# First tile's loads, weight slab and norm, the staged x, and the split of the last tile in an eight-core layer kernel

## The edit

Start: the first tile's x goes to `hT` without gaps between its channel blocks. The first two weight slabs are loaded in halves (gate, then up); the first starts at once, the second when the third pair of x blocks has landed, the rest when the fourth has. The gains of the first norm come by a small transfer of their own, the first tile's eight blocks are multiplied by them on VectorE, and the first gate and up groups take these block by block, each group over eight blocks in turn. The first norm's squares are written as bf16 and summed over blocks and partitions by 32 matmuls of 144 columns against ones, into unused columns of PSUM that belong to the first slots. ScalarE loads its table for Ln at the beginning. The second tile's x blocks are asked for two hidden blocks later each (`XA_AFTER`), and its copy into `hT` waits for all of the first tile.

Middle: staged x of tile t waits for the residual additions `hw` of tile t-2 (which need the reloaded h), not for the merge `mm` before them; its transfers have other durations in the scheduler's model.

End: the last down projections of the last tile, before in halves of 320 columns for four of the eight output blocks, are now made for all eight blocks in one part of 400 columns and one of 240 (`ENDS`). In the first part 6 squares are added on VectorE and 2 go directly to TensorE; in the second all 8 do (`END_DIRECT`). The final gains are applied on ScalarE, and the multiplication by the norm is two VectorE operations per part, over four blocks each; GpSimd has no part in it. A part goes out in two transfers instead of four.

```diff
--- before.py
+++ after.py
@@ -68,12 +68,12 @@
 
 WAITED = (("st", "W", LT), ("st", "W", LT - 1))
 
-DIRECT = {("x", 0): 1}
+DIRECT = {}
 DIRECT.update({("W", _t): 2 for _t in range(NT)})
 
-HALVED = (4, 5, 6, 7)
-
-GAINED = (2, 3, 4)
+ENDS = [(0, 400), (400, 240)]
+
+END_DIRECT = (2, KC)
 
 
 
@@ -204,7 +204,7 @@
             self.table = self.TABLE[ev[0]]
             dur += self.LOAD
         self.end[ev] = start + dur + self.LAT[eng]
-        self.clock[eng] = start + (0.6 if eng == "sp" else dur)
+        self.clock[eng] = start + (4.8 if ev[0] == "xs" else 0.6 if eng == "sp" else dur)
         self.seq[eng].append(ev)
         for n in self.next_of.get(ev, ()):
             self.left[n] -= 1
@@ -426,7 +426,7 @@
 
 def XA_AFTER(k):
 
-    return 2 * k + 1
+    return 2 * k + 3
 
 
 def make_order():
@@ -512,37 +514,34 @@
 
     def last_part():
         q, t = LQ, LT
-        first = HALVED[0]
-        for k in range(first):
-            o.add("act", ("sq", "Y", t, k), act_us(t), [("res", q, 1, k)] + (rs_freed_by(("Y", t)) if k == 0 else []),
-                  ring="fs" if k else None, until=("sum", "Y", t, k))
-            if k:
-                o.add("dve", ("sum", "Y", t, k), dve_us(t), [("sq", "Y", t, k), ("sq", "Y", t, 0) if k == 1 else ("sum", "Y", t, k - 1)], 2)
         o.add("act", ("yld", 0), 1.5, [("silu", q, FC - 1)])
-        for h in range(2):
-            for d in HALVED:
-                o.add("pe", ("dh", d, h), pe_ns(11, t))
+        for h, (_, n) in enumerate(ENDS):
+            ns = KC - END_DIRECT[h]
+            us = n / 960.0
+            for d in range(KC):
+                o.add("pe", ("dh", d, h), 11e-3 * (n / 2.4 + 2.5), [("act", q, FC - 1)] if d == 0 and h == 0 else [])
+                if d == 0 and h == 0:
+                    o.pace["dh", 0, 0] = {("act", q, FC - 1): 9e-3 * (n / 2.4 + 2.5)}
                 o.main.append([("dh", d, h)])
-                o.add("dve", ("rh", d, h), dve_us(t) / 2, [("dh", d, h)])
-                own = d == KC - 1
-                o.add("act", ("yq", d, h), act_us(t) / 2, [("rh", d, h), ("yld", 0)], ring="fs",
-                      until=("yst", h) if own else ("ys", d, h))
-                if not own:
-                    o.add("dve", ("ys", d, h), dve_us(t) / 2, [("yq", d, h), ("sum", "Y", t, d - 1) if d == first else ("ys", d - 1, h)], 1)
-            o.add("act", ("yhi", h), act_us(t) / 2, [("ys", KC - 2, h)], ring="fs", until=("yst", h))
-            o.add("dve", ("ylo", h), dve_us(t) / 2, [("yhi", h)], 1)
-            o.add("pe", ("yst", h), pe_ns(3, t), [("ylo", h), ("yq", KC - 1, h)])
+                o.add("dve", ("rh", d, h), 0.1 + us, [("dh", d, h)])
+                free = rs_freed_by(("Y", t)) if d == 0 and ns else []
+                o.add("act", ("yq", d, h), 0.1 + 0.8 * us, [("rh", d, h), ("yld", 0)] + free,
+                      ring="fs" if d >= ns > 0 or d and ns or d == ns else None, until=("yst", h) if d >= ns else ("ys", d, h))
+                if d and d < ns:
+                    o.add("dve", ("ys", d, h), 0.1 + us, [("yq", d, h), ("yq", 0, h) if d == 1 else ("ys", d - 1, h)], 1)
+                o.add("act", ("yg", d, h), 0.1 + 0.8 * us, [("yq", d, h)], 1)
+            if ns:
+                o.add("act", ("yhi", h), 0.1 + 0.8 * us, [("ys", ns - 1, h)], ring="fs", until=("yst", h))
+                o.add("dve", ("ylo", h), 0.1 + us, [("yhi", h)], 1)
+            o.add("pe", ("yst", h), 1e-3 * ((2 if ns else 0) + KC - ns) * (n / 2.4 + 2.5),
+                  ([("ylo", h)] if ns else []) + [("yq", d, h) for d in range(ns, KC)])
+            o.pace["yst", h] = {("yq", KC - 1, h): 0.9e-3 * (KC - 1 - ns) * (n / 2.4 + 2.5)}
             o.stats.append([("yst", h)])
-            o.add("act", ("yln", h), act_us(t) / 2, [("yst", h)])
-            o.add("act", ("yex", h), act_us(t) / 2, [("yln", h)])
-            for k in range(KC):
-                if k in GAINED:
-                    o.add("act", ("yg", k, h), act_us(t) / 2, [("yq", k, h) if k in HALVED else ("sq", "Y", t, k)], 1)
-                    o.add("pool", ("yp", k, h), 0.75, [("yg", k, h), ("yex", h)])
-                else:
-                    o.add("dve", ("yf", k, h), dve_us(t) / 2, [("yex", h)], 3)
-            for c in range(4):
-                o.add("sp", ("yo", c, h), 3.3, [("yp" if k in GAINED else "yf", k, h) for k in (2 * c, 2 * c + 1)])
+            o.add("act", ("yln", h), 0.1 + 0.8 * us, [("yst", h)] + (rs_freed_by(("Y", t)) if h else []))
+            o.add("act", ("yex", h), 0.1 + 0.8 * us, [("yln", h)])
+            for c in range(2):
+                o.add("dve", ("yf", c, h), 0.1 + 4 * us, [("yex", h)] + [("yg", k, h) for k in range(4 * c, 4 * c + 4)], 3)
+                o.add("sp", ("yo", c, h), 3.3, [("yf", c, h)])
 
     def x_norm(t, q):
         prev = ("up", q, FC - 1)
@@ -554,16 +553,16 @@
             for p in range(2):
                 need = [stage_freed_by(t, p, k)]
                 if p == 0:
-                    need += [("mm", t - 2, KC - 1), ("bh1", t - 2, KC - 1)]
+                    need += [("hw", t - 2, KC - 1), ("bh1", t - 2, KC - 1)]
                 if p == 1:
                     need.append(("ln", "x", t))
-                o.add("sp", ("xs", t, p, k), 4.0, need)
+                o.add("sp", ("xs", t, p, k), 8.0 if p == 0 else 4.0, need)
         if t > 1:
             norm("x", t, lambda k: ("xs", t, 0, k), 4, [("uf", q, KC - 1)])
         for k in range(KC):
             o.add("dve", ("uf", q + 1, k), fma_us(t), [("ex", "x", t), ("xs", t, 1, k) if t > 1 else None, prev], 3)
         for c in range(4):
-            need = [("um", 0, 2 * c + 1), ("hst", 0, c)] if t == 1 else [("out", t - 2, c)]
+            need = [("um", 0, KC - 1)] + [("hst", 0, old) for old in range(4)] if t == 1 else [("out", t - 2, c)]
             o.add("sp", ("hx", t, c), 3.3, need)
 
     def mixer_a(m):
@@ -658,12 +657,15 @@
...
-    if 0 in PRE:
-        for k in range(KC):
-            o.add("act", ("pu", 0, k), act_us(0), [("hx", 0, k // 2)])
-    norm("x", 0, lambda k: ("hx", 0, k // 2), 0)
...
-        o.add("dve", ("uf", 0, k), fma_us(0), [("ex", "x", 0)], 2 if 0 in PRE else 0)
+        o.add("dve", ("pv", 0, k), 0.45, [("hx", 0, k // 2)], -1)
+    for k in range(KC):
+        o.add("act", ("sq", "x", 0, k), act_us(0), [("hx", 0, k // 2)])
+    o.add("pe", ("st", "x", 0), 2.0, [("sq", "x", 0, k) for k in range(KC)])
+    o.add("act", ("ln", "x", 0), act_us(0, 0.1), [("st", "x", 0)])
+    o.add("act", ("ex", "x", 0), act_us(0), [("ln", "x", 0)])
+    for k in range(KC):
+        o.add("dve", ("uf", 0, k), fma_us(0), [("ex", "x", 0), ("act", 0, 2)], 2)
...
@@ -932,22 +957,52 @@
 
             pe.wait_ge(s_init, 1)
             warm(8)
-            pe.wait_ge(*done("pu", 0, 0))
-            warm(6)
-            for ev in pe_seq:
+            pe.wait_ge(*landed("hx", 0, 0))
+            warm(4)
+            assert pe_seq[:2] == [("gate", 0, 0), ("up", 0, 0)]
+            pe.wait_ge(s_gate[0], 16)
+            pe.wait_ge(s_w[0], 16)
+            n = TL[0] // 2
+            for k in range(KC):
+                pe.wait_ge(*done("pv", 0, k))
+                rhs = pu_at(0, k, TL[0])
+                for b0, ev in ((0, ("gate", 0, 0)), (KC, ("up", 0, 0))):
+                    lhs = wslot[0][:, (b0 + k) * 128:(b0 + k + 1) * 128]
+                    for h in range(2):
+                        last = pe.matmul(in_slot(ev)[:, h * BANK:h * BANK + n], lhsT=lhs, rhs=rhs[:, h * n:(h + 1) * n],
+                                         start=(k == 0), stop=(k == KC - 1))
+                    if k == KC - 1:
+                        last.then_inc(s_step[ev[0]], 1)
+                if k < KC - 2:
+                    warm(1)
+            for ev in pe_seq[2:]:
                 kind, t = ev[0], tile_of(ev)
-                n, ps, g = TL[t] // 2, in_slot(ev), group[ev]
+                n, g = TL[t] // 2, group.get(ev, 0)
+                ps = psum[g % 4]
                 if g >= 4 and takes_slot(ev):
-                    pe.wait_ge(*done(*psum_freed_by(freed_last(slot_seq[g - 4]))))
+                    pe.wait_ge(*done(*psum_freed_by(slot_seq[g - 4])))
                 if kind == "yst":
                     h = ev[1]
-                    pe.wait_ge(*done("ylo", h))
-                    pe.wait_ge(*done("yhi", h))
-                    pe.wait_ge(*done("yq", KC - 1, h))
-                    hi, lo, own = fs_hi(("yhi", h), n), fs_lo(("yhi", h), n), fs_hi(("yq", KC - 1, h), n)
-                    pe.matmul(ps[:, 0:n], lhsT=ones[:], rhs=hi, start=True, stop=False)
-                    pe.matmul(ps[:, 0:n], lhsT=ones[:], rhs=lo, start=False, stop=False)
-                    pe.matmul(ps[:, 0:n], lhsT=ones[:], rhs=own, start=False, stop=True).then_inc(s_step["yst"], 1)
+                    n = ENDS[h][1]
+                    parts = []
+                    if END_DIRECT[h] < KC:
+                        pe.wait_ge(*done("ylo", h))
```

(156 more changed lines are left out.)

64 lines of the change are left out of this document (30 added, 34 removed).

## The computation

```python
h = h + 0.5 * swiglu(rmsnorm(h, ffn1_norm), ffn1_w_gate, ffn1_w_up, ffn1_w_down)   # 1024 -> 2816 -> 1024
u = rmsnorm(h, mix_norm)
a_val, a_gate, b_B, b_C, b_x, g_a, g_b = split(u @ w_in)                           # 7 x 1024
a = silu(layernorm(causal_depthwise_conv(a_val * sigmoid(a_gate), a_dw_w) + a_dw_b)) # 31 taps
y_a = a @ a_w_out
y_b = (b_B * causal_depthwise_conv(b_C * b_x, b_conv_w)) @ b_w_out                 # 3 taps
h = h + (sigmoid(g_a) * y_a + sigmoid(g_b) * y_b) @ w_o
h = h + 0.5 * swiglu(rmsnorm(h, ffn2_norm), ffn2_w_gate, ffn2_w_up, ffn2_w_down)
return rmsnorm(h, final_norm)
```

## The kernel as it stood

| | us |
|---|---|
| timed runs, median (lowest to highest) | 3180.0 (3035.6 to 3283.1) |
| profiled execution, its own time | 3016.03 |
| its span (slowest core) | 3014.5 |
| spans of the 8 cores | 3008.7 to 3014.5 |
| PE busy | 2977.1 (99%) |
| VectorE busy | 2396.2 (79%) |
| ScalarE busy | 790.0 (26%) |
| GpSimd busy | 323.0 (11%) |

### Profiler output for the unedited kernel

One profiled execution on the slowest core, in us unless ns is written; L12 is line 12 of the kernel. 1 busy time (PEld: TensorE's weight loads), 2 busy tenths in 40 slices (PEclk: granted clock), 3 DMA queues, 4 the chain that ended last, 5 costly groups with the idle time before them and its releaser, 6 DMA issues.

```text
span 3014.5 us, 47451 instructions; the slowest of 8 cores (3008.7 to 3014.5 us)
## 1 busy us (share of the span) xinstructions
PE 2977.1 (99%) x17118; PEld 1677.0 (56%) x17118; DVE 2396.2 (79%) x2483; ACT 790.0 (26%) x1029; POOL 323.0 (11%) x610
## 2 busy tenths in 40 slices
PE   8999999999999999999999999999999999999997
PEld 5755567675444444444444444445664454557775
DVE  4579995799999638999987437999998269999543
ACT  3221233412113314112123214112224141124412
POOL 1101011011001000000001000001111000011111
PEclk8999999999999999999999999999999999999999
DMA  9995499989547567547646567455975564549874
GB/s 182 160 181 99 75 168 160 191 127 205 92 63 137 88 138 150 81 75 155 144 80 131 90 124 153 74 81 102 200 140 101 92 129 67 100 75 174 160 121 86
DMA packets 111540, 373.15 MB, mean 124 GB/s; under 512 B 11856, under 2 KB 14032, under 8 KB 111312
## 3 DMA queue, kind: packets, MB, share of 16 engines
q0 software_dynamic: 86400, 277.91, 57.7%
q1 hardware_dynamic: 24768, 92.02, 9.6%
q10 hardware_dynamic: 144, 0.17, 0.0%
HBM read 614.37 MB, written 33.55 MB: 215 GB/s over the span
## 4 chain that ended last, share of the span: by engine, by line
PE 96%; DMA 2%; DVE 1%; issue 0%; ACT 0%; DVEq 0%; SPq 0%; ACTq 0%; POOLq 0%
PE ps L1008 96%; DMA region<-xT 1%; PE ps L961 1%; DMA wslot<-wpack 0%; DMA hT<-xT 0%; DVE hT L1309 0%; DVE hT L1288 0%; DVEq L798 0%; ACT fs L1049 0%; DVE rs L1317 0%; DVE acc L1462 0%; DVE region L1456 0%; PE ps L971 0%; ACT fs L1098 0%; SPq L1522 0%
## 5 line engine op out<-in xcount | busy, mean ns | idle before, releaser
L1008 PE MATMUL ps<-uT,wslot 128*128 128x480 bf16 (+2 forms) x11136 | 1965.4, 338 | 12.2 <-DMA wslot<-wpack 5.0
L1008 PEld LDWEIGHTS ps<-uT,wslot 128*128 128x128 bf16 x11136 | 1091.8, 98 | 869.1 <-issue 15.5
L1363 DVE SCALAR_TENSOR_TENSOR acc<-abuf,vecs_sb,acc 128x960 f32<-128x960 f32 (+2 forms) x1200 | 1218.5, 1062 | 14.4 <-ACT acc L1157 2.7
L1008 PE MATMUL ps<-region,wslot 128*128 128x480 bf16 (+2 forms) x4104 | 723.7, 338 | 0.0
L1483 POOL DMA_DIRECT2D wslot<-wpack x600 | 316.9, 528 | 2657.4 <-PE ps L1008 2621.4
L1008 PEld LDWEIGHTS ps<-region,wslot 128*128 128x128 bf16 x4104 | 401.6, 98 | 312.9
L1028 ACT ACTIVATE ff<-ps 128x960 f32<-128x960 f32 (+2 forms) x197 | 171.5, 871 | 862.7 <-PE ps L1008 862.4
L1246 DVE TENSOR_TENSOR region<-ff,ps 128x960 bf16<-128x960 f32 (+2 forms) x219 | 218.5, 998 | 90.4 <-PE ps L1008 85.2
L1008 PE MATMUL ps<-acc,wslot 128*128 128x480 bf16 (+2 forms) x1632 | 276.9, 328 | 0.7 <-DVE acc L1462 0.4
L1008 PEld LDWEIGHTS ps<-acc,wslot 128*128 128x128 bf16 x1632 | 159.2, 98 | 111.6 <-issue 2.6
L1317 DVE TENSOR_TENSOR rs<-rs,fs 128x960 f32<-128x960 f32 (+2 forms) x125 | 126.6, 1013 | 37.9 <-ACT fs L1098 37.6
(11 more groups left out here) (87 smaller groups left out, 941.8 us busy)
## 6 DMA issues: line engine op xcount, KB each, us to landing
wslot<-wpack POOLq DMA_DIRECT2D x400, 512.0 KB, 6.3
wslot<-wpack POOLq DMA_DIRECT2D x160, 352.0 KB, 5.0
region<-xT SPq DMA_DIRECT2D x32, 480.0 KB, 10.5
hT<-xT SPq DMA_DIRECT2D x12, 960.0 KB, 22.1
h<-hT SPq DMA_DIRECT2D x12, 960.0 KB, 9.7
hT<-h SPq DMA_DIRECT2D x12, 960.0 KB, 6.4
outT<-hT SPq DMA_DIRECT2D x12, 960.0 KB, 11.6
wslot<-wpack POOLq DMA_DIRECT2D x40, 256.0 KB, 5.6
```

What stands on the lines that cost most here:

```text
L1008: last = pe.matmul(ps[:, h * BANK:h * BANK + n], lhsT=lhs, rhs=rhs[:, h * n:(h + 1) * n], start=(k == 0), stop=(k == nk - 1))
L1363: dve.scalar_tensor_tensor(out=a, in0=ab_at(m, j, k, TL[m]), scalar=vcol(V_ADW + j * CA + k), in1=a, op0=ALU.mult, op1=ALU.add).then_inc(m ...
```

## Expected

The prediction took the kernel to be bound by TensorE, busy 2977.1 of 3014.5 us. Gains of 7 (start), 5 (end) and 3 us (middle) summed to 15 us off the profiled 3016.0 us: 3001 us, range 2984 to 3038.

## Measured

New time over old: 0.993, so faster.

The runs compared with each other took 3012.7 to 3017.1 us with the change (median of all six runs 3016.5) and 3035.6 and 3037.7 us without it: ratio 0.993, 95% interval 0.9906 to 0.9954, so faster by 0.7%, and the same by the bound of 2%. The median of the kernel before (3231.6 over its six runs) lies higher because some executions, of either kernel, have one die at a much lower clock; such executions are left out of every comparison here.

The account below looks back on a forecast made before the run.

Parts of the forecast that it names:

- the 37 us in which TensorE did not work: Whole span: first 30 us, last 16 us and a few waits between, said to hold everything the change can win.
- the three terms below: Forecast gains by place in the kernel: 7 us at the start, 5 at the end, 3 in the middle.
- The first two groups follow x's chunks and end near 17 us: 7 us won.: Start: slab halves load beside x, first two groups end near 17 us, the fourth begins near 22.7 us; 7 us won.
- charged 1 us to x: Start: with transfers saturated, x itself should land about 1 us later, already included in the 17 us.
- The 4.2 us wait for a ScalarE that stood behind staged x should go: 3 us won.: Middle: TensorE's 4.2 us wait for ScalarE disappears; 3 us won, as other orders shift a little.
- The strongest way to the other side: Middle: staged x too late for three tiles' norms, TensorE held some 25 us each, 3090 us; slower by over 2%: 0.04.
- I count 11 us: 5 us won: End: last projection matmul to span end falls from 16.1 to 11 us by 240-column last part, direct sums, two wide multiplications.

## Afterwards

### Why the prediction came near in its sum and missed in its steps

**The main cause of the measured gain.** The change takes 17.7 us off, 0.6% (2998.1 against 3015.8 us, medians of runs of one job in which all eight cores were at the same level). The time lies in the stretches in which TensorE stood still or ran at half clock: 8.2 us in the middle, 6.9 us at the end, 3.0 us at the start, means of eight cores. The 2350 us between the middle and the end did not change by more than 0.3 us. The bound, TensorE busy 99% of the span, was read rightly. That everything to be won lay in the 37 us in which TensorE did not work left out the time at half clock, in which it counts as busy.

**Sum and level.** Forecast were 15 us and 3001 us; in the first job the time was 3016.5, in a later one 2998.1. The step that failed is the level: the 15 us were taken from the profiled execution's 3016.0 us as if it were the time of a typical execution and as if all cores ran at one clock, while every timed run of the kernel before had taken 3035.6 us or more. In the first job's profile the changed kernel had 14 to 16 stretches of 5 to 8 us at a granted clock of 0.81 on each core of one die, 15 us in all, so that this die took 3006 to 3015.5 us in its compared runs while the other took 2993 to 2998. The kernel before took 3035.6 and 3037.7 us there, not 3016; what its cores did in those runs is not on record. The measured ratio, 0.993, is between these two raised levels, and that the 15 us of the forecast and the 17.7 us of the later job lie so near each other is in part luck, as the three terms below were each off, in both directions.

**"The first two groups follow x's chunks and end near 17 us: 7 us won."** This failed. The first weight slab was issued at 1.6 us, where the kernel before issued it at 8.9 us behind the first transfer of x:

```profile
8.85 0.71 POOL L1483 DMA_DIRECT2D wslot<-wpack  x1 [8.15 <-DMA hT<-xT]
```

Loading beside four transfers of x it still landed nearly with them, at 17.4 us on the slowest core (15.5 to 17.6 on all cores of two profiles). So all 32 matmuls of the first groups ran when most of x had landed, the first of them at half pace (four in 1.12 us, later in 0.65; on core 0 the granted clock is 0.50 until 19.9 us), and ended at 24.0 us; the fourth group began at 28.1, not 22.7, and the start brought 3.0 us. With the third and fourth transfer of x held back until the slab had landed, the groups began at 12.7 to 13.1 us and the norm's sums stood 3.1 to 4.6 us earlier on four cores, which shows the cause, while on the other four the later slabs came late and the slowest core gained nothing. The prediction had noted that the transfers were saturated there, and charged 1 us to x for it. That was about right (1.1 and 1.3 us in the means of the cores of two profiles); the slab itself, for which it charged nothing, took 14 to 16 us from issue to use.

**"The 4.2 us wait for a ScalarE that stood behind staged x should go: 3 us won."** Staged x is the input of a later tile, loaded early for its norm. The mechanism was right, the size was not: the stretch lost 8.2 us, and with the wait and the model durations of staged x put back in the changed kernel 6.6 of them were gone again. Two terms were missing. In the wait TensorE's clock fell to half; the window of the kernel before around the end of its wait on core 1 shows it, with 25 matmuls in 7 us:

```profile
556.00:563.00 7.00, 5.67 (x25) 3.55 (x26) 4.75 (x5) 3.14 (x5) 0.00 (x0) 0.52 1.02 203
```

And there was a second wait, for the norm's sums, 2.6 us on that core. On core 1 the terms add up: 5.4 us of the first wait, some 2.7 us for 5.7 us of work at 0.52 (an estimate), and 2.6 us of the second make 10.7 us, and the stretch became 10.5 us shorter. What takes the second wait away is open. Delaying the transfers of staged x alone cut it to 0.4 us on that core, which fits a collision with the reload of h, but not on two others (1.5 and 1.9 us), and it was short (0 to 1.1 us) also where staged x was started as early as before and only the start and the end of the change were left.

The way in which the first wait goes was also not as a reader of the diff would think. Only delaying the transfers made it worse, 3021.4 us and a wait of 11.9 us on that core, since the queue of ScalarE still held the squares ahead of the activation that TensorE waited for. The longer durations in the scheduler's model, with no transfer delayed, took the wait away on all cores and 4.9 us off the stretch. In the changed kernel ScalarE squares staged x (L1160) between the activations that free TensorE's PSUM slots (L1091), and waits for no transfer; its timeline on core 1:

```profile
544.89 0.99 ACT L1160 ACTIVATE rs<-region 128x960 f32<-128x960 f32 x1
547.63 0.65 ACT L1091 ACTIVATE ff<-ps 128x576 f32<-128x576 f32 x1 [1.75 <-PE ps L1068]
548.18 0.99 ACT L1160 ACTIVATE fs<-region 128x960 f32<-128x960 f32 x1
```

The Trainium skill says in "TensorE: Matmul & The Clock Gate", under "Architectural detail", that ScalarE and VectorE take their queues strictly in order. The trace agrees: in the kernel before, on core 1, the activation that TensorE waited for ran only at 556.45 us, behind two squares that had stood 2.9 and 4.1 us for their data.

**"The strongest way to the other side": staged x too late, 25 us for each of three tiles.** It did not happen with the whole change. (The 3090 us given for it are three such waits on top of 3016 us; with the forecast gains of start and end it is 3079.) Half of its mechanism is real, though: with only the wait of staged x moved behind the residual additions, and the order of the queues left, the worst wait on core 1 grew by 6.5 us, once and not three times. In the changed kernel the transfers of staged x start 16 us later on core 1 (529.9 instead of 513.8 us) and each lands sooner: their median from issue to landing fell from 19.0 to 10.6 us, in the views of that tile before and in the later profile of the change.

```profile
DMA to landing us min/median/max: 6.6/19.0/37.7
```

```profile
DMA to landing us min/median/max: 8.3/10.6/19.4
```

With the wait moved and nothing else the median was 16.8 us, so the later start is not all of it.

**"I count 11 us: 5 us won" at the end.** It is 9.2 and 6.9 us. The forecast gave no price to its steps. The uneven split and the direct sums, which it named first, brought only 1.3 us, as two equal parts of 320 columns and two direct squares each took 10.5 us. The wait for the last sum fell from 4.9 to 0.8 us (1.3 with equal parts), and the multiplications on VectorE behind the last norm from 4.30 to 2.23 us (2.89 with equal parts).

### What to carry to other kernels

When a transfer is moved later, move what reads it in every in-order queue as well; here the order alone won 4.9 us of a stretch and the delay alone lost 2.5. Where the DMA engines are full, price a load by the transfers that run beside it until it lands, not by its issue; here a slab issued 7 us earlier was used only 1 us earlier. And when a change is worth half a per cent, compare each core of one level with its like: the slowest core of eight shows the disturbed one.

### What the runs showed of the hardware

- On core 1 of the kernel before TensorE waited 5.4 us, until 557.3 us. The granted clock fell to half (1.2 instead of 2.4 GHz) at 556.0 us and stayed there for 6.8 us, as the window from 556 us above has it (0.52). In the changed kernel, without the wait, it stayed at 1.00 there.
- A third level of the clock, 0.81, came in stretches of 5 to 8 us on the four cores of one die in the first profile of the changed kernel, with TensorE busy throughout and eight cores at work. The Trainium skill tells of it in "TensorE: Matmul & The Clock Gate", under "Seeing it yourself": a limiter takes a whole die to 13/16 of its clock when three of its cores run dense matmuls, and holds it while the load lasts. The level agrees; its hold does not, since all eight cores worked for 3 ms at 99% and it lasted 79 to 87 us in sum on one die, and not at all on the other die or in the other seven profiles of this study. Nor did it take that die as one: cores 4 and 5 had 14 stretches at the same times, cores 6 and 7 had 16, and some of these have no counterpart on the other pair (one at 1167 us on cores 6 and 7, one at 1418 us on cores 4 and 5).
- In 10 of 18 compared runs of two later jobs the kernel before had one or two pairs of neighbouring cores at a clock near 0.985 that took 26 to 29 us longer than the rest. No profile caught one, so what these stretches look like, and whether the change makes them rarer (none in 4 runs, against 4 of 7 of the kernel before beside them), stays open.
